# Hybrid decoder step on one core: the late half of the query weights fetched in sixteen pieces of unequal height

## The chip, the cores and the metric

The program runs on one core of one Trainium2 chip. The metric is the device time of one execution in microseconds (us); lower is better. A core has five engines: TensorE (PE in the profile, its weight loads PEld), VectorE (DVE), ScalarE (ACT), GpSimd (POOL) and SyncE (SP). Transfers between the chip's main memory and the on-chip memory (128 partitions) are issued by SP, ACT or POOL and carried out by 16 DMA engines which all of them share.

## The reference, cut to what matters

One decoder layer for 256 prompt tokens and 32 sample tokens with D_MODEL 1024 in float32: a mixer (window attention and gated linear attention side by side, merged by gates), then an expert layer with residual, then a norm. The expert layer, PEER, is the part that this change touches:

```python
def one_block(hb):
    q = (hb @ w_q).reshape(PEER_BLOCK, PEER_HEADS, 2, PEER_HALF)
    s = jnp.einsum('thcd,hcnd->thcn', q, sub_keys).astype(jnp.float32)
    sv, si = lax.top_k(s, PEER_TOPK)
    ...
    eidx = jnp.take_along_axis(cidx, fpos, axis=-1)
    wts = jax.nn.softmax(fv, axis=-1)
    act = jax.nn.gelu(jnp.einsum('thk,td->thk', u[eidx], hb), approximate=False)
    return jnp.einsum('thk,thkd->td', (wts * act), v[eidx])
```

Each token has 8 heads and each head picks 16 of 16,384 experts, each a row `u` and a row `v` of 1024 numbers. The 288 tokens that are kept therefore need 36,864 pairs of rows of 8 KB.

## The kernel before, in words

The first 220 us compute the mixer. From then on the program is one loop over `q` = 0 to 287 (`NQ`), the gather loop. Step `q` belongs to a unit `u` of 32 steps: unit 0 is the sample tile C, units 1 to 4 are the first prompt tile A (two heads a unit), units 5 to 8 the second, B.

In each step POOL issues one indirect transfer (L668, `uv<-in_peer_uv,idx`): 128 rows of 8 KB, one into each partition of a buffer `uv[s]`, 1 MB in all. DVE multiplies the `u` half with the token's rows and sums (L2039), ACT makes the factor (L1446 to L1457), PE adds the weighted `v` half to the sums (L1134, semaphore `combined`). POOL issues the transfer of step `q` as soon as the buffer that it writes has been combined (`pool.wait_ge(combined, BEFORE[q] + 1)`). The buffers are a queue that `OPENS` and `CLOSES` widen and narrow: 4 at the start, 6 from step 4, 8 from step 16, two of them taken away at step 24 (6 remain), 8 again from step 29 and 10 from step 34 to the end. Those two are numbers 10 and 11: they lie in slot 0 of the ring of weights, which the gather loop borrows for a while (`LENT` is the last step that uses one).

The list of experts of a later unit is computed inside the loop, at fixed steps: `head_queries` (L1057) multiplies the tile with the query weights `w_peer_q`, whose second half, columns 512 to 1023 with 2 MB, is the unit named `wq1b`. Unit 3 is the first that needs it, in its two pieces behind steps 53 and 54.

SP issues all the weights in the order of the list `UNITS`. `wq1b` is the last of them. When slot 0 has come back (`sp.wait_ge(combined, LENT + 1)`), SP issues it (L544), every piece that `unit_dmas` returns adding 16 to the slot's semaphore, and `unit_ready` waits for the sum of all of them. In the kernel before `unit_dmas` returns one piece for it: 128 partitions, each with 8 rows of 2 KB. After it SP has only the stores of the results, the first at step 38 (L582).

Of the kernel before, what the change touches and what calls it, by code (L numbers as in the profile page):

```python
# [15 lines left out]
P = 128  # L16
# [93 lines left out]
def psum_jobs():  # L110
# [37 lines left out]
         ("ga1", 0, "gb3"), ("gr0", 1, "qb1"), ("gr1", 2, "ga3"), ("wa", 3, "pvB"), ("wb", 4, "pvB"), ("wo0", 0, "ga7"),  # L148
         ("wo1", 5, "o2"), ("wq0", 6, "o1"), ("wq1", 0, "woC"), ("wo0b", 3, "za7"), ("wq1b", 0, "lent")]
SLOT_OF = {n: s for n, s, _ in UNITS}  # L150

NS = 8
GROUPS = 32
# [140 lines left out]
def hybrid_step(nc, x_prompt, x_sample, cache_k, cache_v, state_gla, meta_tokens, g_mix, w_in, w_gate_up, b_gate,  # L294
                sinks, g_gla, w_a, w_b, w_out, g_ffn, w_pq, sub_keys, peer_uv, g_final, cst_in,
                y_prompt, y_sample, nk_prompt, nv_prompt, ns_prompt, nk_sample, nv_sample, ns_sample):
    with ExitStack() as ctx:
# [194 lines left out]
        def slot(unit, k):  # L492
            i = SLOT_OF[unit]
            whole = ring[:, i, :] if i < RING else tslots[i - RING][:, :]
            return whole.rearrange("p (k n) -> p k n", k=k)

        def unit_dmas(unit):
            if unit == "wa":
                wav = w_a[0].rearrange("(g j d) n -> g d j n", g=AKV, j=AG)
                return [(slot(unit, AG)[0:AD], wav[0]), (slot(unit, AG)[AD:P], wav[1])]  # L500
            if unit == "wb":
                return [(slot(unit, BH), w_b[0].rearrange("(h e) n -> e h n", h=BH))]
            full = slot(unit, KT)
            if unit == "kv":
                return [(full[:, :, 0:256], w_in_v[:, :, K0:K0 + 256]),
                        (full[:, :, 256:256 + RANK], w_in_v[:, :, LR0:LR0 + RANK])]
            if unit[0:2] == "wo" or unit[0:2] == "wq":
                n, w = int(unit[2]), w_out if unit[1] == "o" else w_pq
                return [(full, w[0].rearrange("(k p) n -> p k n", p=P)[:, :, 512 * n:512 * n + 512])]
            at = dict(q=Q0, vb=VB0, gb=GB0, qkb=QB0, ga0=GA0, ga1=GA0 + 512, gr0=GR0, gr1=GR0 + 512)[unit]  # L510
            return [(full, w_in_v[:, :, at:at + 512])]

        landed_at, total = {}, [0] * 7
        for name, i, _ in UNITS:
            total[i] += 16 * len(unit_dmas(name))
            landed_at[name] = total[i]

        def unit_ready(eng, unit):
            eng.wait_ge(unit_landed[SLOT_OF[unit]], landed_at[unit])

# [3 lines left out]
        def _(sp):  # L524
# [4 lines left out]
            for unit, i, last in UNITS:  # L529
# [13 lines left out]
                for dst, src in unit_dmas(unit):  # L543
                    sp.dma_start(dst, src).then_inc(unit_landed[i], 16)  # L544
# [1626 lines left out]
```

## Time and profile before

| what | value |
|---|---|
| time of the kernel before, median of 3 runs | 969.79 us (966.94 to 970.5) |
| the profiled execution's own time | 967.28 us |
| its span in the profile | 965.3 us |
| granted TensorE clock, mean share of full speed | 0.749 |
| busy: PE, DVE, ACT, POOL | 733.1, 592.2, 383.4, 296.9 us |
| moved by the DMA engines | 347.44 MB, of it 306.16 MB on the queue of POOL's transfers |

The profile is of one execution; its own time is 2.0 us longer than its span and 2.5 us shorter than the median. Busy times are sums over the whole span; a stage of the program is read from the views that are cut by time.

### The profile page before, as it was taken

To read this page: it belongs to the slowest core of one execution; us is meant where nothing else is said; L and a number is where in the kernel's file an instruction comes from. 1 tells how busy PE (TensorE), PEld (TensorE's weight loads), DVE (VectorE), ACT (ScalarE), POOL (GpSimd) and SP (SyncE) were. 2 spreads that over 40 slices of the span, in tenths; PEclk is the share of its full clock that TensorE was granted. 3 is DMA by queue.
4 is the path that set the end of the run, shared out by engine and by line. 5 is a ranking of instruction groups with operands and counts; after the bars stand their busy time and mean duration, and the time that the engine had idled before them with its cause. 6 is when DMAs were issued, how large, how long until landed. Compare 5 with 4: busy or idle time off the path is not lost.

```text
span 965.3 us, 13809 instructions
## 1 busy us (share of the span) xinstructions
PE 733.1 (76%) x4618; PEld 380.1 (39%) x4618; DVE 592.2 (61%) x1472; ACT 383.4 (40%) x1175; POOL 296.9 (31%) x317
## 2 busy tenths in 40 slices
PE   6999989999999777766756656765865866766664
PEld 5777767577666423213312312311411411211121
DVE  2121463563747898767777667777766766755454
ACT  2141533232244454436564334345334334333344
POOL 3100010203232543432343443333333343343330
PEclk9999999999999787855776855855755755555555
DMA  9932229627999999999999999999999999999993
GB/s 336 305 110 88 88 88 272 258 66 295 421 426 422 426 425 427 426 426 426 428 426 426 426 427 426 425 428 423 427 426 426 425 428 426 427 426 426 427 425 144
DMA packets 67675, 347.44 MB, mean 360 GB/s; under 512 B 8931, under 2 KB 14150, under 8 KB 30726
## 3 DMA queue, kind: packets, MB, share of 16 engines
q0 software_dynamic: 42352, 306.16, 75.6%
q1 hardware_dynamic: 25120, 40.34, 12.3%
q8 instruction: 37, 0.61, 0.2%
q14 instruction: 32, 0.26, 0.1%
q10 hardware_dynamic: 134, 0.08, 0.0%
HBM read 344.03 MB, written 3.54 MB: 360 GB/s over the span
## 4 chain that ended last, share of the span: by engine, by line
DMA 43%; PE 34%; DVE 10%; issue 8%; ACT 5%; POOL 0%; DVEq 0%; POOLq 0%; ACTq 0%
DMA uv<-in_peer_uv,idx 42%; PE ps L707 10%; PE ps L1134 5%; DVE uv L2039 3%; PE ps L1147 3%; PE ps L1057 3%; PE ps L817 2%; PE ps L1111 1%; PE ps L699 1%; PE ps L798 1%; ACT acts L1454 1%; ACT wz L1457 1%; ACT acts L1446 1%; ACT L1446 1%; DMA cst<-shape_constants 1%
## 5 line engine op out<-in xcount | busy, mean ns | idle before, releaser
L2039 DVE CUSTOM_DVE_ANT_0 uv<-ps,uv 128x1024 f32<-128x1024 f32 x288 | 350.9, 1223 | 191.5 <-DMA uv<-in_peer_uv,idx 160.7
L1134 PE MATMUL ps<-uv,wz 128*32 128x256 f32 x2304 | 265.3, 548 | 199.2 <-ACT wz L1457 198.3
L668 POOL DMA_INDIRECT uv<-in_peer_uv,idx x288 | 274.3, 952 | 462.4 <-PE ps L1134 400.0
L1446 ACT ACTIVATE acts<-dots 128x1 f32<-128x1 f32 x288 | 58.1, 202 | 363.9 <-DVE dots L2039 361.5
L1134 PEld LDWEIGHTS ps<-uv,wz 128*32 128x32 f32 x2304 | 54.0, 129 | 376.6 <-ACT wz L1457 355.2
L707 PE MATMUL ps<-hT,ring 128*128 128x256 f32 (+2 forms) x512 | 123.0, 399 | 0.0
L707 PEld LDWEIGHTS ps<-hT,ring 128*128 128x128 f32 x512 | 96.1, 190 | 22.6 <-issue 1.0
L1457 ACT ACTIVATE wz<-cst,acts 128x32 f32<-128x32 f32 x288 | 92.5, 321 | 9.4
L1454 ACT ACTIVATE acts<-acts,wT 128x1 f32<-128x1 f32 x288 | 84.8, 295 | 9.3
L1111 PE MATMUL ps<-hla,e 128*128 128x512 f32 x160 | 75.0, 558 | 9.4 <-DVE dots L2039 8.3
L1111 PE MATMUL ps<-hlb,e 128*128 128x512 f32 x128 | 73.2, 670 | 0.0
L619 POOL TENSOR_TENSOR vblk<-vb,cst 32x1024 f32<-32x1024 f32 x4 | 7.6, 1906 | 152.7 <-PE ps L888 104.3
L1111 PEld LDWEIGHTS ps<-hla,e 128*128 128x128 f32 x160 | 31.1, 243 | 50.7 <-issue 25.6
L1111 PEld LDWEIGHTS ps<-hlb,e 128*128 128x128 f32 x128 | 30.3, 294 | 44.8 <-issue 38.2
L1147 PE MATMUL ps<-tslot,mT 128*128 128x256 f32 x128 | 32.1, 402 | 0.0
L1147 PEld LDWEIGHTS ps<-tslot,mT 128*128 128x128 f32 x128 | 24.7, 200 | 7.0 <-issue 2.9
L2039 DVE DVE_READ_ACCUMULATOR2_ANT dots<- 128x1 f32 x288 | 23.9, 83 | 0.0
L1057 PEld LDWEIGHTS ps<-hT,ring 128*128 128x128 f32 x128 | 19.8, 244 | 4.8 <-issue 4.8
L1057 PE MATMUL ps<-hT,ring 128*128 128x128 f32 x128 | 21.6, 338 | 0.0
L1446 ACT ACT_TABLE_LOAD x16 | 20.5, 1283 | 0.3
L1057 PEld LDWEIGHTS ps<-hT,tslot 128*128 128x128 f32 x96 | 15.0, 246 | 3.7 <-issue 3.7
L1057 PE MATMUL ps<-hT,tslot 128*128 128x128 f32 x96 | 16.1, 336 | 0.0
(338 smaller groups left out, 715.5 us busy)
## 6 DMA issues: line engine op xcount, KB each, us to landing
ring<-in_w_in SPq DMA_DIRECT2D x8, 2048.0 KB, 8.4
uv<-in_peer_uv,idx POOLq DMA_INDIRECT x288, 20.0
tslot<-in_w_out SPq DMA_DIRECT2D x2, 2048.0 KB, 19.7
ring<-in_w_peer_q SPq DMA_DIRECT2D x2, 2048.0 KB, 18.5
tslot<-in_w_branch_a SPq DMA_DIRECT2D x2, 1024.0 KB, 10.6
tslot<-in_w_branch_b SPq DMA_DIRECT2D x1, 2048.0 KB, 17.4
ring<-in_w_out SPq DMA_DIRECT2D x1, 2048.0 KB, 8.9
tslot<-in_w_peer_q SPq DMA_DIRECT2D x1, 2048.0 KB, 8.6
```

The source lines that it names most:

```text
L668: pool.indirect_dma_start(uv[s][:, :], None, peer_uv, bass.IndirectOffsetOnAxis(ap=idx[:, u, at:at + 1], axis=0)).then_inc(uv_landed[s], 16)
L699: ins = pe.matmul(bank[0:r, 0:n], hT[:, k, COL[t]:COL[t] + r], w[:, k, c0:c0 + n], start=(k == 0), stop=(k == KT - 1))
L707: ins = pe.matmul(bank[0:n, 0:width], w[:, k, c0:c0 + n], hT[:, k, 0:width], start=(k == 0), stop=(k == KT - 1))
L817: ins = pe.matmul(out, w[:, j, mt * P:mt * P + P], rows[:, j, 0:AB], start=(j == 0), stop=(j == 3))
L1057: ins = pe.matmul(bank[:, hh * P:hh * P + P], w[:, k, c0:c0 + P], hT[:, k, COL[t]:COL[t] + P], start=(k == 0), stop=(k == KT - 1))
L1111: ins = pe.matmul(ps[:, half_of(k) + n, :], e8[:, v, :], rows[:, cols], start=True, stop=True)
L1134: ins = pe.matmul(ps[32 * c:32 * c + 32, bank, c0:c0 + 256], wz[q % NS], uv[s][:, D + 256 * c:D + 256 * c + 256], start=opens, stop=True, ...
L1147: ins = pe.matmul(out[:, 0:256], mT[:, k, COL[t]:COL[t] + P], w[:, k, c0:c0 + 256], start=(k == 0), stop=(k == KT - 1))
L1446: act.activation(acts[:, 0, s:s + 1], dots[:, s:s + 1], ACT.Gelu).then_inc(gelu_done, 1)
L1454: act.activation(acts[:, 1, s:s + 1], acts[:, 0, s:s + 1], ACT.Copy, scale=wT[:, u, at:at + 1]).then_inc(factored, 1)
L1457: act.activation(wz[s], C_("slots")[:, 32 * (g % 4):32 * (g % 4) + 32], ACT.Copy, scale=acts[:, 1, s:s + 1]).then_inc(wz_ready, 1)
L2039: dve.tensor_tensor_reduce(u, rows, u, 1.0, 0.0, ALU.mult, ALU.add, dots[:, s:s + 1]).then_inc(dotted, 1)
```

## The change

`unit_dmas` returns sixteen pieces for `wq1b`, cut by partitions: the first takes partitions 0 to 14, the next the 14 after them, and so on down to a piece of one partition, then a last one of 8. Rows, bytes and destinations are the same in sum. No other function is edited; all line numbers behind the new code move by 10.

```diff
+LATE_PIECES = (*range(15, 0, -1), 8)
+assert sum(LATE_PIECES) == P
+
 NS = 8
...
             if unit[0:2] == "wo" or unit[0:2] == "wq":
                 n, w = int(unit[2]), w_out if unit[1] == "o" else w_pq
+                if unit == "wq1b":
+                    rows, at, pieces = w[0].rearrange("(k p) n -> p k n", p=P)[:, :, 512 * n:512 * n + 512], 0, []
+                    for lanes in LATE_PIECES:
+                        pieces.append((full[at:at + lanes], rows[at:at + lanes]))
+                        at += lanes
+                    return pieces
                 return [(full, w[0].rearrange("(k p) n -> p k n", p=P)[:, :, 512 * n:512 * n + 512])]
```

On SP, the queue that issues the weights, the last transfers of weights and the first store stood like this before (destination, source, shape; `junk` is a table of constants, `tslot_142` holds `wo0b`, `ring` is slot 0, `xqc` is the first result):

```order
L575 DMA junk<-shape_constants 128x1024
L544 DMA tslot_142<-in_w_out 128x8x512
L532 DMA gffn<-in_g_norm_ffn 128x1024
L544 DMA ring<-in_w_peer_q 128x8x512
L582 DMA out<-xqc 32x256 x4
```

In the changed kernel the same place of SP's queue, without the pieces of 11 to 3 partitions, reads:

```order
L542 DMA gffn<-in_g_norm_ffn 128x1024
L554 DMA ring<-in_w_peer_q 15x8x512
L554 DMA ring<-in_w_peer_q 14x8x512
L554 DMA ring<-in_w_peer_q 13x8x512
L554 DMA ring<-in_w_peer_q 12x8x512
...
L554 DMA ring<-in_w_peer_q 2x8x512
L554 DMA ring<-in_w_peer_q 1x8x512
L554 DMA ring<-in_w_peer_q 8x8x512
L592 DMA out<-xqc 32x256 x4
```

One transfer became sixteen at the same place; nothing before or behind it moved, and the other engines' queues are as they were.

## Rows read from the trace of the kernel before

**Rows 1.** The page: chain of work that ended last, by engine, then by line.

```profile
DMA 43%; PE 34%; DVE 10%; issue 8%; ACT 5%; POOL 0%; DVEq 0%; POOLq 0%; ACTq 0%
DMA uv<-in_peer_uv,idx 42%; PE ps L707 10%; PE ps L1134 5%; DVE uv L2039 3%; PE ps L1147 3%; PE ps L1057 3%; PE ps L817 2%; PE ps L1111 1%; PE ps L699 1%; PE ps L798 1%; ACT acts L1454 1%; ACT wz L1457 1%; ACT acts L1446 1%; ACT L1446 1%; DMA cst<-shape_constants 1%
```

**Rows 2.** Busy time by stretch; last two columns: busy share of DMA engines, GB/s.

```profile
241.00:266.00 25.00, 24.93 (x155) 17.21 (x153) 18.02 (x36) 6.56 (x24) 7.55 (x8) 1.00 1.02 423
288.50:306.00 17.50, 15.98 (x91) 11.61 (x89) 12.77 (x49) 10.30 (x22) 4.71 (x5) 0.90 1.02 420
316.00:345.00 29.00, 22.65 (x148) 11.88 (x146) 24.76 (x73) 16.43 (x42) 13.46 (x13) 0.75 1.01 427
400.00:500.00 100.00, 65.00 (x426) 24.52 (x420) 72.81 (x182) 51.48 (x157) 37.86 (x40) 0.66 1.01 427
800.00:900.00 100.00, 66.00 (x377) 19.61 (x370) 60.01 (x119) 35.59 (x124) 37.83 (x40) 0.55 1.01 427
900.00:940.00 40.00, 26.84 (x147) 7.69 (x146) 21.34 (x36) 16.68 (x55) 14.35 (x15) 0.50 1.01 426
```

**Rows 3.** Waits, 400 to 940 us: who for whom, us in total, times, longest.

```profile
POOL uv L668 <- PE ps L1134: 317.2, 190, 4.5
...
DVE uv L2039 <- DMA uv<-in_peer_uv,idx: 145.3, 158, 2.2
```

**Rows 4.** The tile uv, 288 to 316 us: gathers, from issue to landing.

```profile
DMA to landing us min/median/max: 8.3/9.7/11.4
```

**Rows 5.** The tile uv, 400 to 940 us: the same.

```profile
DMA to landing us min/median/max: 13.2/20.2/22.6
```

**Rows 6.** Chain that ended last, its end: start us, us, what.

```profile
930.71 20.90 DMA uv<-in_peer_uv,idx
951.61 0.03 issue
...
962.16 0.48 DVE h L2102
```

**Rows 7.** SP's timeline: the weights of the branches, and the unit wq1b.

```profile
144.53 1.37 SPq L544 DMA_DIRECT2D tslot<-in_w_branch_a  x2
145.95 0.60 SPq L544 DMA_DIRECT2D tslot<-in_w_branch_b  x1
...
288.08 0.37 SPq L544 DMA_DIRECT2D ring<-in_w_peer_q  x1
345.30 1.75 SPq L582 DMA_DIRECT2D out<-xqc  x4
```

**Rows 8.** The page's DMA issues: count, KB each, median us from issue to landing.

```profile
uv<-in_peer_uv,idx POOLq DMA_INDIRECT x288, 20.0
...
ring<-in_w_peer_q SPq DMA_DIRECT2D x2, 2048.0 KB, 18.5
tslot<-in_w_branch_a SPq DMA_DIRECT2D x2, 1024.0 KB, 10.6
tslot<-in_w_branch_b SPq DMA_DIRECT2D x1, 2048.0 KB, 17.4
```

**Rows 9.** Line 1057: the products with wq1b, first and last start us.

```profile
L1057 PE MATMUL ps<-hT,ring x128: 275/275/582, 381.0 to 759.4; 128*128 128x128 f32 x128
```

**Rows 10.** Busy time by stretch while branch_a (64 partitions), then branch_b (128) land.

```profile
150.00:152.00 2.00, 2.00 (x9) 1.25 (x8) 0.00 (x0) 0.38 (x1) 0.00 (x0) 1.00 1.01 213
154.00:156.00 2.00, 2.00 (x11) 1.71 (x10) 1.65 (x5) 0.00 (x0) 0.00 (x0) 1.00 1.02 201
158.00:160.00 2.00, 2.00 (x11) 1.76 (x10) 1.65 (x6) 0.23 (x1) 0.00 (x0) 1.00 1.02 408
```

**Rows 11.** The page's DMA queues: packets, MB, share of 16 engines' span.

```profile
q0 software_dynamic: 42352, 306.16, 75.6%
q1 hardware_dynamic: 25120, 40.34, 12.3%
q8 instruction: 37, 0.61, 0.2%
q14 instruction: 32, 0.26, 0.1%
```

## The prediction

> **What bounds the kernel now.** I read the chain of work that ended last first: 43% of the span are waits for transfers, 42% for the gathers of the expert rows alone [rows 1]. Then I cut the span into stretches, because a share of the whole says nothing of the stage in which the change sits. From 241 us to 940 us the DMA engines are busy all the time (share 1.01 to 1.02) and move 420 to 427 GB/s, while PE falls from 25 of 25 us to 66 of 100 [rows 2]. So from the start of the gather loop on, bytes through the DMA engines set the pace. The waits say the same: between 400 and 940 us DVE waits 145.3 us for landings, and POOL's 317.2 us of waiting for PE are waits for a free buffer, which comes only after a landing [rows 3]. A gather takes 9.7 us from issue to landing between 288 and 316 us, when 6 to 8 buffers circle, and 20.2 us later with 10 [rows 4, 5], although the 1.05 MB need only 1.05 MB / 427 GB/s = 2.46 us: the rest is queueing. The chain ends with a 20.90 us wait for the last gathers and some 11 us of arithmetic behind it [rows 6].
>
> The reader is to take one thing from it: no DMA engine has spare time after 241 us. Whatever makes one engine later by x us makes all gathers later by x, since a gather has landed only when its slowest engine has, and nothing later gives it back.
>
> **The change, part by part.** *Issuing.* SP needed 0.37 us for the one transfer, and 0.60 to 0.69 us each for three others [rows 7]. Sixteen cost 6 to 11 us on SP. Its next work is the store at 345.30 us, 57 us later [rows 7], so this is hidden; it would cost something only beyond those 57 us.
>
> *Arrival.* The whole load waits 18.5 us to land as the median of two such [rows 8]. Its first reader, PE at L1057, comes at 381.0 us [rows 9], 93 us after the issue. A later landing is hidden up to there. If sixteen pieces came one after the other, each as long as the whole load alone (2.10 MB / 427 GB/s = 4.9 us, so 79 us), they would still be in time.
>
> *The bytes.* They are the same, 2.10 MB. Spread evenly over 16 engines, as now, they cost each engine 64 rows of 2 KB at 2.05 KB / (427 / 16 GB/s) = 0.077 us: 4.9 us for everyone.
>
> *The share of each engine.* No row of before shows a piece with fewer than 16 partitions on a busy chip, so this is an assumption: a piece of n partitions uses n engines, one partition each, always beginning at the same engine. Then the first engine takes one partition of 8 rows of each piece of 15 down to 2 and of the last, 15 × 8 = 120 rows, and about one row of the piece of one partition: 121 rows. The second has as many, and the shares fall to nothing at the sixteenth engine.
>
> The Trainium skill, DMA: Bandwidth & Descriptors, section Why a DMA increments its semaphore by 16 and not by 1, states just that for SP's transfers: as many engines as divide the slowest dimension, at most 16, the lowest-numbered ones. No row here shows it.
>
> *The price of a row.* Here the trace has a warning. `branch_a` comes in two transfers of 64 partitions, `branch_b` in one of 128, issued back to back [rows 7]. While the first two land, 201 to 213 GB/s flow, with `branch_b` 408, and in both stretches the engines count as fully busy [rows 10]. The pieces of this change reach 15 partitions or fewer, and beside them the gathers fill every partition at full rate. So a 2 KB row does not take 0.077 us. From below it costs these 0.077 us (no collision). From the rows of `branch_a`, two writers on one way make it twice that, 0.15 us: the least that a row meets, as a gather is always under way into that group. If all four or so neighbours of a piece stand in the same way with it, it is five times, 0.385 us. I take 2.5 times, 0.19 us, nearer to the row that is measured: a gather in the way nearly always, a neighbour for some of the time (a row of 0.19 us follows a gather row of 8.2 KB / 26.7 GB/s = 0.31 us, so a neighbour's row is under way 38% of the time).
>
> The Trainium skill, SBUF — State Buffer, section Door 1: The DMA port swizzle, has a rule for it: the bandwidth goes by how many of 16 ports the partitions reach, 0 to 63 reach eight of them, and four neighbouring partitions share one. The trace agrees for 64 partitions, with 201 to 213 against 408 GB/s [rows 10]. By the rule a piece of 15 reaches four ports, a quarter of the rate, so by that page's 27.2 GB/s a port the 16 pieces would need some 35 us even without gathers: an estimate from that page, and it speaks against the change.
>
> *The sum.* First engine after: 121 × 0.19 = 23.0 us for its weights, against 4.9 us before, so it falls 18.1 us behind. How much of that reaches the end depends on how far this engine was from being the last one. The queues of kind instruction give the engines unequal work: 37 and 32 packets, 0.2% and 0.1% of 16 × 965.3 us, that is some 31 and 15 us of engine time [rows 11]. Dealt evenly they would be 2.9 us an engine; if one engine had all of the smaller queue, it would end up to 15 us after one that has none. I take 6 us, between 0 and 15, as what the first engine may lose before it is the last one. The end moves by 18.1 − 6 = +12.1 us: 967.28 + 12.1 = 979.4 for the profiled execution, and as the median of the runs stood 2.5 us above that one, 981.9, so 982 us.
>
> While it lasts, the first engine alternates one gather row with one weight row, 121 rounds of 0.31 + 0.19 = 0.50 us, 60 us in all, so the load lands about 349 us, and a gather takes 8 × 0.50 = 4.0 us instead of 2.46. Behind the late landing stand DVE's product, PE's combine and then POOL's issue for the same buffer; they have room (PE 22.65 of 29 us at 316 to 345 us [rows 2]), so they follow and add nothing.
>
> If the pieces were dealt evenly over all 16 engines instead, everybody would have 64 rows at 0.19 us, 12.2 instead of 4.9 us: +7.3 us, 977 us. The sign does not hang on the assumption on shares, but on the collisions.
>
> **The rivals.** *No collisions, so nothing to see.* If a row costs 0.077 us also in short pieces (the two queues may be slow in `branch_a` for its own sake, its source being cut in two as well), the first engine loses 121 × 0.077 − 4.9 = 4.4 us, less than the 6 us it may lose: 968 to 972 us. Against it stands the clean factor of two in [rows 10]. Chance 0.22.
>
> *The change relieves the engine that is last* (the other side). The engine that carries most instruction packets [rows 11] ends last; if it is one of the highest ones, it is spared up to 64 × 0.077 = 4.9 us and all gathers end earlier: 965 us. It needs rows in the pieces below 6 + 4.9 = 10.9 us / 121 = 0.09 us, else the first engine becomes last and eats the gain. No view shows the engines apart, so nothing but the unequal queues speaks for it. Chance 0.07. The Trainium skill, DMA: Bandwidth & Descriptors, section Latency and other measured facts, calls the engines 7 and 15 usually the slowest, which would favour this rival for 15; no row here shows it.
>
> *Full collisions.* With 0.385 us the first engine needs 46.6 us, 41.7 more than before, 35.7 after the 6: 1006 us. For it speaks that the pieces keep all their engines in the same few partitions at the same time; against it that the engines drift apart after a few rows. Chance 0.13 for four times the price (0.308 us, 37.3 us) and above, over 996 us.
>
> **How the numbers follow.** The forecast, a collision price of 0.13 to 0.3 us a row and a time of 975 to 996 us, has 0.58. Half a percent, 4.8 us, is about what a measurement of this kernel can tell from no change: 965.0 to 974.6 us. Slower by more is the forecast and full collisions, 0.71; no difference 0.22; faster 0.07. The range reaches into the rival without collisions, down to 967 us, and up to 997 us (four times the row price: 37.3 − 4.9 − 6 = +26.4 us on 969.8): it leaves out the 0.07 and most of the 0.13.
>
> **What the profile of the changed kernel would show.** Sixteen issues on SP from about 288 us, each below 0.7 us, and no wait of L1057 for the ring. Between 290 and 345 us the DMA engines still fully busy but well under 420 GB/s: 15 gathers and 2.1 MB in 60 us are 17.8 MB / 60 us, about 300 GB/s. There the gathers take longer from issue to landing than 9.7 us, and DVE waits for them. After 360 us again 427 GB/s and about 20 us to landing, everything shifted by 12 us. If the rate stays at 420 GB/s and the end is where it was, the collision price is wrong; if the rate falls and the end does not move, the distance to the last engine is; an end more than 30 us later would mean that pieces of few partitions collide much harder than halves did.

## The result, and the profile after

The change makes the kernel slower: 990.7 us median (990.41 to 992.86) against 968.41 us of the kernel before on the same chip, a ratio of 1.0242 with a 95% interval of 1.0228 to 1.0256; the medians are 22.3 us apart. The forecast was +12 us. The profiled execution took 990.41 us, its span is 988.6 us, 23.3 us longer than before. All line numbers are 10 higher than before.

The page's chain of work that ended last, by engine and by line, answers to [rows 1]:

```profile
DMA 47%; PE 34%; DVE 7%; issue 7%; ACT 5%; POOL 0%; DVEq 0%; POOLq 0%; ACTq 0%
DMA uv<-in_peer_uv,idx 46%; PE ps L717 10%; PE ps L1144 5%; PE ps L827 3%; PE ps L1157 3%; PE ps L1067 2%; PE ps L1121 2%; DVE uv L2049 2%; PE ps L709 1%; PE ps L808 1%; ACT acts L1464 1%; ACT wz L1467 1%; ACT acts L1456 1%; DMA cst<-shape_
```

Waiting for gathers grew from 42% to 46% of the span. Where, the stretches show. Columns as in [rows 2]; the last two are the busy share of the DMA engines and GB/s.

```profile
241.00:266.00 25.00, 24.93 (x156) 17.29 (x158) 17.33 (x37) 6.55 (x24) 7.52 (x8) 1.00 1.02 423
288.50:306.00 17.50, 15.99 (x90) 11.57 (x89) 12.49 (x47) 10.18 (x21) 4.79 (x6) 0.90 1.03 292
306.00:316.00 10.00, 7.62 (x59) 4.95 (x57) 5.39 (x10) 2.46 (x9) 3.82 (x5) 1.00 1.02 298
316.00:330.00 14.00, 2.81 (x18) 0.91 (x18) 7.39 (x16) 4.35 (x11) 4.70 (x5) 0.54 1.02 253
330.00:345.00 15.00, 11.83 (x72) 6.58 (x70) 7.73 (x25) 2.46 (x9) 3.77 (x4) 0.63 1.02 290
345.00:360.00 15.00, 10.69 (x55) 5.25 (x54) 9.60 (x28) 9.32 (x22) 2.83 (x3) 0.71 1.01 365
360.00:375.00 15.00, 10.93 (x63) 3.79 (x63) 14.50 (x53) 5.89 (x20) 5.66 (x6) 0.72 1.01 423
400.00:500.00 100.00, 72.34 (x463) 29.88 (x463) 69.31 (x170) 46.47 (x145) 37.90 (x40) 0.65 1.01 425
```

Up to 288 us and from 360 us on the rate is that of before. Between them lie five stretches with 250 to 365 GB/s, while the busy share stays at 1.01 to 1.03. The engines count as busy, but took longer for the same rows. What they moved less than before is (420 − 292) × 17.5 + (427 − 298) × 10 + (427 − 253) × 14 + (427 − 290) × 15 + (427 − 365) × 15 = 8,950 KB (GB/s times us gives KB), and at 427 GB/s that is 21 of the 23.3 us. So nearly the whole loss arises here, and nothing later gives it back. PE is busy for only 2.81 of 14 us in 316 to 330 us, because it waits for gathers.

The gathers, from issue to landing, in 288 to 316, 316 to 360 and 400 to 960 us, against [rows 4, 5]:

```profile
DMA to landing us min/median/max: 15.6/22.6/32.1
...
DMA to landing us min/median/max: 21.6/30.1/37.6
...
DMA to landing us min/median/max: 13.0/20.2/23.0
```

The chain of waits in 280 to 400 us has one piece that the kernel before did not have, 34.41 us for one gather (start us, us, what):

```profile
317.22 34.41 DMA uv<-in_peer_uv,idx
```

SP's timeline (start us, us, then what was issued) answers to [rows 7], and the line that multiplies with `wq1b` to [rows 9]:

```profile
287.93 32.08 SPq L554 DMA_DIRECT2D ring<-in_w_peer_q  x16
363.35 1.73 SPq L592 DMA_DIRECT2D out<-xqc  x4
```
```profile
L1067 PE MATMUL ps<-hT,ring x128: 274/276/583, 401.4 to 781.4; 128*128 128x128 f32 x128
```

The sixteen issues took 32 us, 2 us each on the mean and not 0.4 to 0.7, but the next work of SP came 43 us after them. The first reader came at 401.4 us, 20 us later than before, like everything else.

What grew is told by the DMA queues in 291 to 330 us: packets, MB, share of 16 engines' time (q0 is POOL's queue, the gathers; q1 is SP's, here the weights). Before, then after:

```profile
q0 software_dynamic: 1977, 14.41, 87.6%
q1 hardware_dynamic: 1040, 2.10, 13.9%
```
```profile
q0 software_dynamic: 1240, 9.03, 86.1%
q1 hardware_dynamic: 820, 1.50, 16.0%
```

A share of 39 us × 16 engines, divided by the packets, is the mean time of one: a gather packet took 0.276 us before (0.876 × 624 / 1977) and 0.433 us after; a packet of weights 0.083 and 0.122 us. (The queues' tiny completion packets are in these means.) Of the excess in this stretch 1240 × 0.157 = 195 us of engine time are in gathers and only 820 × 0.039 = 32 us in weights. So six sevenths of the excess in this stretch stand in transfers that the change does not touch.

### The profile page after: what moved, and what is told of

It is laid out like the page before. It is cut to its first block, busy times and chain, and to the rows that moved or that the text cites. A ratio compares the mean times of both kernels' runs of the same rounds, so it can differ in the third digit from the quotient of the medians.

```text
span 988.6 us, 13824 instructions
## 1 busy us (share of the span) xinstructions
PE 742.5 (75%) x4618; PEld 382.3 (39%) x4618; DVE 593.1 (60%) x1472; ACT 383.7 (39%) x1175; POOL 296.9 (30%) x317
## 4 chain that ended last, share of the span: by engine, by line
DMA 47%; PE 34%; DVE 7%; issue 7%; ACT 5%; POOL 0%; DVEq 0%; POOLq 0%; ACTq 0%
DMA uv<-in_peer_uv,idx 46%; PE ps L717 10%; PE ps L1144 5%; PE ps L827 3%; PE ps L1157 3%; PE ps L1067 2%; PE ps L1121 2%; DVE uv L2049 2%; PE ps L709 1%; PE ps L808 1%; ACT acts L1464 1%; ACT wz L1467 1%; ACT acts L1456 1%; DMA cst<-shape_constants 1%; DVE pick L1956 1%
## 5 line engine op out<-in xcount | busy, mean ns | idle before, releaser
L1144 PE MATMUL ps<-uv,wz 128*32 128x256 f32 x2304 | 269.4, 555 | 197.9 <-ACT wz L1467 197.2
L1121 PE MATMUL ps<-hla,e 128*128 128x512 f32 x160 | 81.9, 605 | 24.4 <-DVE dots L2049 18.7
L1121 PEld LDWEIGHTS ps<-hla,e 128*128 128x128 f32 x160 | 33.8, 264 | 69.7 <-DVE dots L2049 35.8
## 6 DMA issues: line engine op xcount, KB each, us to landing
uv<-in_peer_uv,idx POOLq DMA_INDIRECT x288, 20.2
```

Source lines behind the costliest of these rows:

```text
L1121: ins = pe.matmul(ps[:, half_of(k) + n, :], e8[:, v, :], rows[:, cols], start=True, stop=True)
L1144: ins = pe.matmul(ps[32 * c:32 * c + 32, bank, c0:c0 + 256], wz[q % NS], uv[s][:, D + 256 * c:D + 256 * c + 256], start=opens, stop=True, ...
```

## The experiments

All runs of this table take the changed kernel and cut `wq1b` in another way; in the diffs a piece is (first partition, number, step). Ratios are to the kernel before on the same chip, whose median was 967.0 to 968.4 us beside each group. Packet times are worked out as above, 291 to 330 us; they are means over the stretch, also over the part of it in which a run's load has already landed.

| run | pieces of `wq1b` | ratio (95% interval) | gather packet |
|---|---|---|---|
| before | 128 | 1 | 0.276 us |
| the change | 15, 14, ... 1, 8 neighbours | 1.0242 (1.0228 to 1.0256) | 0.433 us |
| e1 | 8 of 16 neighbours | 1.0156 (1.0139 to 1.0173) | 0.446 us |
| e2 | 15, 14, ... 1, 8, each 9 apart | 1.0132 (1.0101 to 1.0164) | 0.330 us |
| e3 | 96, 17, 15 neighbours | 1.0077 (1.006 to 1.0094) | |
| e4 | 96, 31, 1 neighbours | 1.0136 (1.012 to 1.0153) | |
| e5 | 8 of 16, each 8 apart | 1.0053 (1.0032 to 1.0073) | 0.328 us |
| e6 | 8 of 128, one slice of weights each | 1.0004 (0.999 to 1.0018) | 0.276 us |
| e9 | 4 of 32 neighbours | 1.0079 (1.0057 to 1.0101) | 0.329 us |
| e10 | 2 of 64 neighbours | 1.0071 (1.0049 to 1.0094) | 0.332 us |
| e11 | 8 of 16, each 4 apart | 1.007 (1.0044 to 1.0096) | 0.322 us |

### Collisions or shares: e1 and e2

```diff
-LATE_PIECES = (*range(15, 0, -1), 8)
+LATE_PIECES = [(16 * i, 16, 1) for i in range(8)]
```

> The load is cut into eight pieces of 16 neighbouring partitions, so every engine has its 64 rows again and only the pieces stay narrow. Collisions in narrow pieces (the forecast): in the changed kernel 121 rounds took some 67 us, 0.55 us each against 0.31 us for a gather row alone, so 64 rounds lose 64 x 0.24 = 15.6 us, 10.7 us more than the 4.9 us of before: 976 to 982 us. Unequal shares alone (the first engine simply has more rows): nothing, 966 to 971 us. A price for each transfer: half of the change's, 979 us, which the run that cuts by columns must tell from collisions.

982.49 us (981.08 to 982.74), 1.0156. Even shares take away only a third of the loss: +15 us remain. Busy time by stretch, columns as above:

```profile
291.00:300.00 9.00, 7.54 (x39) 5.26 (x38) 7.98 (x36) 6.24 (x14) 1.49 (x3) 0.81 1.02 272
300.00:310.00 10.00, 10.00 (x59) 7.62 (x58) 5.70 (x14) 3.26 (x6) 4.12 (x5) 1.00 1.03 261
...
320.00:330.00 10.00, 1.64 (x16) 0.20 (x8) 4.42 (x8) 2.95 (x8) 1.89 (x2) 0.50 1.02 259
330.00:345.00 15.00, 13.14 (x74) 7.50 (x74) 13.03 (x39) 3.62 (x14) 3.94 (x4) 0.64 1.01 401
```

The same low rate as after the change, but it ends soon after 330 us. The queues in 291 to 330 us:

```profile
q0 software_dynamic: 1127, 8.19, 80.6%
q1 hardware_dynamic: 1097, 2.02, 21.8%
```

A gather packet takes 0.446 us here, with even shares: pieces of sixteen neighbours are enough for that.

```diff
+SPLITS = ((15,), (8, 7), (14,), (13, 1), (12, 2), (11, 3), (10, 4), (9, 5), (8, 6))
+LATE_PIECES = sorted(((i + 9 * sum(s[:j]), n, 9) for i, s in enumerate(SPLITS) for j, n in enumerate(s)), key=lambda x: -x[1])
```

> The same sixteen numbers of partitions, 15 down to 1 and 8, so the same shares of the engines and as many transfers, but the partitions of a piece are 9 apart instead of neighbours. Collisions: a weight row meets only the gather row of the group that it writes to, 0.15 us instead of more, so the first engine loses 121 x 0.15 - 4.9 = 13 us, less up to 6 us for its distance to the last engine: 975 to 982 us. Unequal shares alone, or a price for each transfer: as the change, 988 to 993 us.

978.34 us (976.95 to 983.35), 1.0132. The same sixteen lengths, so the same unequal shares, but partitions 9 apart: nearly half of the loss is gone, and a gather packet takes 0.330 us. So nearly half of the price goes with the place of the partitions alone.

```profile
q0 software_dynamic: 1605, 11.67, 84.8%
```

### One engine with much more: e3 and e4

```diff
+LATE_PIECES = [(0, 96, 1), (96, 17, 1), (113, 15, 1)]
```

> Three pieces: 96 partitions (6 for each engine), 17 (a number that no count of 2 to 16 engines divides, so by the assumption on shares all on the first engine) and 15. The first engine has 24 partitions, 192 rows, the others 56 or 48, and in the piece of 17 it meets no neighbour, only the gather row of the group. Collisions: 136 rows at 0.15 and 56 at 0.077 us are 24.7 us, 19.8 more than before, less 0 to 6 us: 982 to 988 us. Shares alone, at the change's 22.3 us for 57 more rows (0.39 us a row): 128 more rows are +50 us, 1018 us. If the assumption on shares is wrong, 968 to 975 us.

974.09 us (973.48 to 975.61), 1.0077. If 17 partitions go to one engine, this one fetches 48 + 136 + 8 = 192 rows, against 121 in the changed kernel. SP and the queues (345 to 360 us; the last line is the kernel before in the same stretch) support that:

```profile
288.40 43.98 SPq L551 DMA_DIRECT2D ring<-in_w_peer_q  x3
```
```profile
q0 software_dynamic: 830, 6.04, 96.9%
q1 hardware_dynamic: 222, 0.21, 4.0%
...
q1 hardware_dynamic: 192, 0.13, 2.7%
```

Three issues hold SP for 44 us. Of the 222 packets 192 are those of the first store, as in the kernel before; the other 30 are weights that still trickle where even pieces have long landed. So the assumption on shares stands, although the time lies in the 968 to 975 us that were expected if it was wrong: what was too high is the price of such a share. Where the loss arose, the stretches show:

```profile
300.00:310.00 10.00, 10.00 (x59) 7.63 (x58) 5.64 (x16) 3.58 (x6) 3.88 (x5) 1.00 1.02 334
320.00:330.00 10.00, 7.96 (x47) 3.90 (x47) 9.72 (x30) 2.59 (x10) 5.04 (x5) 0.62 1.01 420
330.00:345.00 15.00, 11.62 (x82) 6.50 (x81) 9.85 (x28) 9.58 (x22) 3.80 (x5) 0.87 1.02 362
```

The rate is low while the piece of 96 lands (291 to 310 us, some 3 us lost) and again behind the third issue, which ends at 332 us, when the piece of 15 lands (330 to 345 us, some 2 us lost). Between them, with only the 17 partitions left, it is 420 GB/s: 28 packets of weights in 10 us on one engine hardly slow the stream at that time. Whether this engine's delay costs something later is open; in 470 to 490 us the rate dips once more, to 383 and 357 GB/s, and nothing shows why.

```diff
+LATE_PIECES = [(0, 96, 1), (96, 31, 1), (127, 1, 1)]
```

> As the run with 17, with 31 partitions on the first engine alone: 6 + 31 partitions and one row, 297 rows. Collisions: 248 rows at 0.15 and 49 at 0.077 us are 41.0 us, 36 more than before, less 0 to 6 us: 998 to 1004 us. Shares alone at 0.39 us a row: +91 us, 1059 us. From the two runs together the price of a row (their difference by some 105 rows) and the distance of the first engine to the last one (what is left at none) can be worked out: with 0.15 us the difference is 16 us.

980.22 us (979.99 to 983.92), 1.0136. The trickle can now be read alone: 43 packets in 15 us (345 to 360), 2.9 a us. One engine that alternates between a gather row (0.31 us) and a weight row (0.077 us) would do 2.6 a us, so this is about one engine's pace.

```profile
q1 hardware_dynamic: 43, 0.09, 1.5%
```

Here most of the price has another cause. Busy time by stretch, and the line that reads the load (its PE weight loads; first and last start):

```profile
360.00:375.00 15.00, 10.29 (x46) 3.52 (x50) 9.43 (x24) 4.10 (x15) 4.72 (x5) 0.50 1.01 422
375.00:390.00 15.00, 9.40 (x48) 2.81 (x40) 13.05 (x34) 6.16 (x15) 3.77 (x4) 0.50 1.01 411
390.00:400.00 10.00, 6.59 (x36) 3.11 (x28) 4.57 (x10) 3.28 (x12) 2.83 (x3) 0.50 0.95 353
403.00:410.00 7.00, 7.00 (x44) 5.89 (x44) 1.23 (x2) 0.07 (x1) 0.94 (x1) 0.70 0.09 36
410.00:420.00 10.00, 9.54 (x78) 3.92 (x76) 8.20 (x19) 5.77 (x21) 5.35 (x6) 1.00 0.92 331
```
```profile
L1064 PEld LDWEIGHTS ps<-hT,ring x50: 186/333/338, 402.7 to 479.9; 128*128 128x128 f32 x50
```

PE could not start its products before 402.7 us, nothing was combined, no buffer came free, and the DMA engines were 9% busy for 7 us. The prediction had called a late landing hidden up to the first reader; here that limit has been passed. Counted as above, the profiled execution (983.92 us, the slowest of the four) lost some 5 us up to 390 us, most of it while the piece of 96 landed, and some 11 us in 390 to 420 us. What the delay of the one engine would have cost without this wait, the run does not show.

### What narrowness is: e5 and e6

```diff
+LATE_PIECES = [(i, 16, 8) for i in range(8)]
```

> Eight transfers of 16 partitions as in the run of even pieces, but partitions 8 apart, so that piece i holds partitions i, i+8, and so on. If the rows of a piece are dealt in order over the engines, every engine fetches the very rows that it fetches for one transfer of 128. Theory of collisions (neighbouring partitions of a piece lie in the way of each other's writes): about the time of before, 965 to 971 us, and 420 GB/s or more from 290 to 345 us. Theory of a price per piece or per cut (the queue, more transfers in flight, shorter runs of rows on an engine): the 982 us of the even pieces again, with 260 GB/s. In between, 972 to 978: both hold a part, and the part of the cut alone is the excess over 967.

973.98 us (972.54 to 974.64), 1.0053. In between the two levels: a third of the even pieces' price, gather packets of 0.328 us.

```profile
q0 software_dynamic: 1586, 11.57, 83.4%
q1 hardware_dynamic: 1152, 2.10, 18.4%
```

```diff
-                    rows, at, pieces = w[0].rearrange("(k p) n -> p k n", p=P)[:, :, 512 * n:512 * n + 512], 0, []
...
+                    rows = w[0].rearrange("(k p) n -> p k n", p=P)[:, :, 512 * n:512 * n + 512]
+                    return [(full[:, k:k + 1], rows[:, k:k + 1]) for k in range(KT)]
```

> Eight transfers of all 128 partitions with one 128-row slice of the weights each: as many transfers as in the run of even pieces, the same shares, no narrow piece. Theory of collisions: as before, 965 to 971 us, 420 GB/s or more. Theory of a price per transfer: 978 to 982 us. Should this and the stride of 8 differ, narrowness in itself (one row group per engine at a time) has a price apart from the neighbourhood of its partitions.

968.56 us (966.33 to 970.6), 1.0004. As many transfers, the same bytes in the same runs of 2 KB, and no price; the queues read like those of before:

```profile
q0 software_dynamic: 1976, 14.39, 87.5%
q1 hardware_dynamic: 1152, 2.10, 14.0%
```

So eight transfers cost no more than one, within 0.2%. What costs is which partitions a piece reaches. One rival stays: in each of these cuts the rows of the source in main memory change along with the partitions, and no run moves only one of the two. That the rows clash where they are written is therefore argued and not shown.

### Height or place: e9, e10, e11

```diff
+LATE_PIECES = [(32 * i, 32, 1) for i in range(4)]                          # e9
+LATE_PIECES = [(0, 64, 1), (64, 64, 1)]                                    # e10
+LATE_PIECES = [(64 * h + r, 16, 4) for h in range(2) for r in range(4)]    # e11
```

> Four transfers of 32 neighbouring partitions, shares even, two neighbours on each engine. Theory of places: an engine that writes where another engine's gather rows go makes both wait, and the price goes by how many places to write a piece reaches at a time. Runs so far: 128 partitions by slices, no price; 16 partitions 8 apart, +6; 16 neighbours, +15.5. In the trace of before, 64 neighbours reached half the rate of 128 (201 to 213 against 408 GB/s), so they reach half of the places. If 32 neighbours reach half as well, this costs what 8 apart cost, 972 to 975 us. Rival, the price falls with the height of a piece, 128/height less: half of the 16 neighbours' 15.5, or 975 to 977. The Trainium skill, in SBUF, State Buffer, under the first door, has 32 neighbours and 64 neighbours on 8 of 16 ports and 16 neighbours on 4, which is the first theory.

> Two transfers of 64 neighbouring partitions, four neighbours on each engine. Places: half of them again, so the same 972 to 975 us as for 32 if only their number counts, and less, 969 to 972, if it counts too that half of the engines then write where their own gather rows go. Height: a quarter of 15.5, so 970 to 972. No price at all (966 to 969) would say that two large pieces are as good as one.

> Eight transfers of 16 partitions, 4 apart, so that the engine that gets element j writes near partition 4j, as with 64 neighbours, but in pieces as small as those of the even pieces. Places: the same as for 64 neighbours, within 1.5 us of that run. Height: as 8 apart or as the even pieces, 973 to 982 us, and well above the 64 neighbours. The two runs together tell the place from the height.

975.21 us (974.64 to 976.45), 974.91 us (973.65 to 975.59) and 973.55 us (972.72 to 977.24): ratios of 1.0079, 1.0071 and 1.007, no difference among them. The gathers' queue in 291 to 330 us, in the three runs in this order:

```profile
q0 software_dynamic: 1587, 11.56, 83.8%
```
```profile
q0 software_dynamic: 1571, 11.44, 83.7%
```
```profile
q0 software_dynamic: 1639, 11.91, 84.7%
```

0.329, 0.332 and 0.322 us a packet, the 0.328 of the 16 that are 8 apart. e9 alone would fit both theories; e10 and e11 do not fit the one of height. The height of a piece does not matter among these: 16 spread, 32 and 64 neighbouring partitions cost the same, and the rows of the source are 4 KB apart in e9 and e10, 16 KB in e11 and 32 KB in e5, which speaks against the source as the cause. That half of the engines would write near their own gather rows in e10 and e11 bought nothing that can be measured.

These means contain some us after the load has landed. In 300 to 310 us it is under way in every run; there the packets (share × 160 us / packets) take 0.278 us before and in e6, 0.349 to 0.368 us in e5, e9, e10 and e11, 0.342 us in e2 and e3, and 0.454 us in e1. The queues of e1, then e10, there:

```profile
q0 software_dynamic: 284, 2.07, 80.5%
...
q0 software_dynamic: 336, 2.47, 77.3%
```

So there are three levels, 0.278, about 0.35 and about 0.45 us. e3 is the warning: what lands there is its piece of 96 neighbours, and that is no cheaper than 64, 32 or 16 spread ones. Only the transfers of all 128 partitions were free.

The Trainium skill, SBUF — State Buffer, section Door 1: The DMA port swizzle, gives each partition one of 16 ports by its number; by that formula 16 neighbours reach 4 ports, and 32 neighbours, 64 neighbours and 16 partitions 4 or 8 apart all reach 8. The Trainium skill, DMA: Bandwidth & Descriptors, section The descriptor swizzle, adds that in a transfer of 128 partitions each engine writes one port. These runs agree with both: no price for 128 (1.0004), 1.0053 to 1.0079 for 8 ports, 1.0156 for 4. The piece of 96 does not fit a count of ports alone: by the same formula it reaches all 16, and beside it a gather packet still took 0.342 us. What a transfer of 128 has beyond that is the one port for each engine, but no run here holds the count and changes only this.

### Without the late half: e7, e8, e12

Slot 0 is fetched a second time only because two gather buffers borrow it. These runs start from the kernel before.

```diff
-OPENS = {0: (0, 1, 2, 3), 4: (10, 11), 16: (8, 9), 29: (5, 6), 34: (4, 7)}
-CLOSES = {24: (10, 11)}
+OPENS = {0: (0, 1, 2, 3), 16: (8, 9), 29: (5, 6), 34: (4, 7)}        # e7, and no wq1b
+CLOSES = {}
...
+OPENS = {0: (0, 1, 2, 3), 4: (10,), 16: (8, 9), 29: (5, 6), 34: (4, 7)}   # e8, half of wq1b
+CLOSES = {24: (10,)}                                                       # e12: {30: (10,)}
```

> From the kernel before: the late half isn't fetched at all. The two gather buffers on its slot are never opened, the half that was fetched early for the decode query stays, and the head queries read that. Theory that bytes over 427 GB/s set the end: 2.1 MB less is 4.9 us less, 962 us. Rival: with four buffers in place of six over steps 4 to 15 the engines run out of work there, some 0.3 us for each of 12 to 20 steps (a landing of 8.3 us at best over three transfers under way is 2.8 us a step, against 2.46): 966 to 968, no gain. A stretch of 241 to 290 us below 420 GB/s would show the rival.

> From the kernel before: one gather buffer is lent in place of two, and half of the late half (1.05 MB, 128 partitions of 8 KB) is fetched again. By bytes 2.5 us less, 964.5 us; with five buffers in steps 4 to 15 little should be lost: 964 to 967. If four buffers suffice, the run without lending is the faster by 2.5 us; if not, this one.

> The kernel with one lent buffer and half of the load, but the buffer is given back after step 28 and not 21, so one more gather goes out at about 292 us, where GpSimd stood idle until 300 us and the engines fell to 356 and 395 GB/s from 300 to 320 us (2.3 us of transfer lost there). Filled, the stretch shows 420 GB/s or more and the time falls by up to 2.3 us against the run with one lent buffer, to 963 to 965 us; the load follows at about 315 us and is due at 381. Rival: GpSimd waits there for something else, and nothing changes, 965 to 967.

e7: 969.94 us (968.36 to 971.49), ratio 1.002 (1.0008 to 1.0032), a little slower. e8: 965.91 us (963.54 to 967.0), 0.9978 (0.9965 to 0.999), which is 0.2% faster than the kernel before and the only gain of the series. e12: 968.02 us (965.49 to 970.95), 1.0 (0.9987 to 1.0013), not the gain over e8 that was expected. The two queues in 300 to 310 us, before, then e7's and e12's gathers:

```profile
q0 software_dynamic: 403, 2.94, 70.0%
q1 hardware_dynamic: 623, 1.25, 32.4%
```
```profile
q0 software_dynamic: 394, 2.90, 81.0%
```
```profile
q0 software_dynamic: 378, 2.77, 73.7%
```

Without the load in it, the stretch moves no more gathers: the engines stand idle a fifth to a quarter of it. They run dry because POOL may not issue; its timeline in e12 (in brackets the idle time before, and who ended it):

```profile
303.35 0.94 POOL L670 DMA_INDIRECT uv<-in_peer_uv,idx  x1 [7.89 <-PE ps L1149]
```

The buffers of step 29 wait for a product of PE, in the kernel before, e7 and e12 alike. In the kernel before the load fell into this gap, so a part of its 4.9 us was never paid; in e12, where half of it follows at 316 us, the gap stands open again. e7 also ran at 389 GB/s from 241 to 266 us with its four buffers, the rival of its expectation.

## Why the prediction was right or wrong, point by point

The direction and the main cause held: a load cut by partitions slows the transfers beside it. The size was about half of the measured one, +12 against +22 us, and two steps behind it were not what happened: who pays for a collision, and how unequal shares reach the end. That 990.7 us lies in the stated range is owed to its width, which went up to a row at four times the price; no mean of a row of weights came near that. Going by its steps:

- **What bounds the kernel**: held. The DMA engines stayed busy at 1.01 to 1.03, and what was lost in 288 to 360 us stood at the end (21 of 23.3 us from the rates alone). It needs two corrections. The engines had no spare time in 300 to 310 us only because this very load filled it (e7, e12). And "whatever makes one engine later by x us makes all gathers later by x" is only half of what e4 shows. While one engine fetches alone there, from 320 to 375 us, the gathers do land later (330 to 375 us: some 27 us from the issue, against 14 to 16 us before), but the stream keeps 420 to 422 of 427 GB/s.
- **Issuing**: 32 us and not 6 to 11, so the step was mis-sized. The third issue of e4, which ended at 375 us while one engine still fetched the second piece, suggests that an issue is held back by the pieces ahead of it. The cover of 57 us held.
- **Arrival**: forecast about 349 us, measured about 359 (SP's queue in 355 to 365 us, then in 359 to 363 us, packets and MB as above; the store follows at 363.35 us). Hidden, as said. e4 shows the edge: at 402.7 us it is not.

```profile
q1 hardware_dynamic: 23, 0.03, 1.0%
...
q1 hardware_dynamic: 1, 0.00, 0.0%
```

- **Share of each engine**: e3 and e4 support that a number that nothing up to 16 divides goes to one engine, 28 packets in 10 us and 43 in 15 us. Which engine that is, is not shown.
- **The price of a row**: this is the step that failed in size. It looked at the rows of the weights alone, 0.19 us each, and left the gather row in its round of "0.31 + 0.19 = 0.50 us" at its old price. Measured, as means over all engines, were 0.122 us for a packet of weights, cheaper than assumed, and 0.433 us for one of the gathers: 0.555 us a round. The gathers bore six sevenths of the excess. The estimate of some 35 us from the Trainium skill, SBUF — State Buffer, section Door 1: The DMA port swizzle, was too high as well: with the ports that each piece reaches and 27.2 GB/s for each of them, the sixteen pieces one after the other come to some 27 us, again an estimate.
- **"If the pieces were dealt evenly ... +7.3 us"**: measured +15 us (e1). That term alone holds some 8 of the missing 10 us.
- **18.1 − 6 = 12.1**: the unequal shares added 0.0242 − 0.0156 = 0.86%, about 8 us, between neighbours, and 0.0132 − 0.0053 = 0.79% between spread pieces (e2 against e5), each uncertain by 2 to 4 us. The prediction's own terms give 57 × 0.19 − 6 = 4.8 us. What the shares did is to make the collisions last: against e1 some 6 of the 8 us are lost in 330 to 360 us, where the changed kernel moves 290 and 365 GB/s and e1 401 and 428, with all engines busy (1.01 to 1.02) in both, and where a gather packet still takes 0.41 and 0.32 us against 0.29 and 0.28. So the loss stands there in longer packets and not in idle engines. The 6 us that the sum takes off for the distance to the last engine were a choice between 0 and 15; no run shows them. That 18.1 − 6 came within a factor of two is so in part luck: a row of weights was priced too high and the gather rows not at all.
- **The rate**: about 300 GB/s was forecast for 290 to 345 us; 292, 298, 253 and 290 were measured. Waits of DVE for landings, longer landings and the return to 427 GB/s and 20.2 us came as described; the shift behind it is 23 us and not 12.
- **The rivals**: no collisions and a relief of the last engine are excluded. Full collisions for the weights (0.385 us a row) did not occur either: the mean row of weights took a third of that, and the price went to the gathers instead.

## What to carry to other kernels

When other traffic fills all partitions and the DMA engines are the bound, try transfers of all 128 partitions first. If pieces are wanted, cut along the free dimension, which was free here, and not by partitions, which cost 0.5 to 2.4% for 2 MB of 347. Price a collision on both sides: what the new rows lose, and what the rows lose that they meet. And before counting a transfer's bytes as time, see what the engines would do in its place: here removing 2 MB gained nothing, since part of it lay in a gap and the two buffers that went with it were missed earlier.

## What the runs showed of the hardware that was not expected

- An engine that is held up counts as busy: the share was 1.02 at 253 GB/s as at 427. The busy share does not tell a full pipe from a jammed one; GB/s beside it does.
- Three levels of a gather packet in 300 to 310 us, 0.278 us beside transfers of 128 partitions, 0.34 to 0.37 us beside 96, 64 or 32 neighbours or 16 spread ones, 0.45 us beside 16 neighbours. Neither the height of a piece nor the number of transfers orders them.
- An issue on SP is not always short: 3 transfers took 44 us (e3) and 85 us (e4, first line below), where 8 even ones took 3.7 us (e1, second line).

```profile
290.43 84.99 SPq L551 DMA_DIRECT2D ring<-in_w_peer_q  x3
```
```profile
288.07 3.66 SPq L551 DMA_DIRECT2D ring<-in_w_peer_q  x8
```
